# Attention score levels moved into the value products, one norm chain for four heads, and forget gate products among the samples' attention steps

## What was changed

In the samples' attention, the first two forget gate products are each cut in two: four of eight contraction steps stand before the window scores of a round, four behind them. The third stands between the transposes of the second round's probabilities and its values, the fourth behind the values. Their sigmoids go to free buffers first. In the HGRN2 group the value products carry levels 1 to 3 and 4 to 6 within them, level 7 follows the first gate product, and the keys' transposes and state sums stand between the gate products; the samples' value rows go to `HOLD`. The sums of squares of the four heads go to 32 partitions each of `HOLD`; one chain over 128 partitions makes the inverse norms of all heads, and four new pairs of matmuls with one row (`rows_of_norm`) spread them to 128 partitions. The rows of the output projection are taken one by one, with the memory's transposes between them.

```diff
     def sample_keys(rd):
         item("wkT", rd, 0)
         item("wkT", rd, 1)
+        item("hf", rd)
+        half("hf", 0, rd)
         item("Sw", rd)
         item("sPT", rd, 0)
         item("sPT", rd, 1)
+    for n in range(2):
+        chunk("hf", n)
     for b in range(4):
         item("skT", 0, b)
     sample_keys(0)
     for b in range(4):
         item("skT", 1, b)
     sample_keys(1)
-    for c in ("hf", "hq"):
-        for n in range(2):
-            by_feature(c, n)
-            if (c, n) == ("hf", 0):
-                item("nsum")
-            if (c, n) == ("hq", 0):
-                item("nT")
+    for h in (2, 3):
+        item("hf", h)
+        half("hf", 1, h % 2, key=("hf", h))
+    item("nsum")
+    for n in range(2):
+        by_feature("hq", n)
+        if n == 0:
+            item("nT")
     item("A", 0, 0)
     item("A", 0, 1)
     for n, c in enumerate(("hi0", "hi1")):
         chunk(c)
         item(c, "p")
-        item(c, "s")
         half(c, 0)
-        half(c, 1, key=(c, "s"))
-        item("A", n + 1)
+        half(c, 1)
+        for L in range(3 * n + 1, 3 * n + 4):
+            item("A", L)
     for m in range(HH):
         if m % 2 == 0:
             chunk("hg", m // 2)
         item("hg", m)
         half("hg", m // 2, m % 2, key=("hg", m))
-        item("A", m + 3)
-    item("A", 7)
+        if m == 0:
+            item("A", 7)
+        elif m < 3:
+            item("klT", 2 * m - 2)
+            item("klT", 2 * m - 1)
+        if m > 1:
+            item("dS", m - 2)
     for h in range(HH):
-        item("klT", h)
-    item("dS", 0)
-    item("dS", 1)
-    item("o", 0)
-    for h in range(HH):
-        if h + 1 < HH:
-            item("o", h + 1)
-        item("osum", h)
-    by_feature("wout", 0)
+        item("o", h)
+    chunk("wout", 0)
+    for m in range(2):
+        item("wout", m)
+        half("wout", 0, m)
     for n in range(2):
...
+            def forget_product(h):
+
+                ps, x = open_item(("hf", h)), splits[("hf", h // 2, h % 2)]
+                pe.wait_ge(sem("weights_lo"), x + 1)
+                for k in range(KT):
+                    for i, (pw, px) in enumerate(passes):
+                        for hf in range(2):
+                            last = mm(ps[:, hf * 512:hf * 512 + HALF], half_of((WH, WL)[pw], x)[:, k, :],
+                                      (OPH, OPL)[px][:, k, hf * HALF:(hf + 1) * HALF],
+                                      start=(k == 0 and i == 0), stop=(k == KT - 1 and i == 2), skip_group_check=True)
+                    if h < 2 and k in (0, KT - 1):
+                        last.then_inc(sem("half_used") if k else psum_full, 1)
+                    elif k == KT - 1:
+                        last.then_inc(psum_full, 1)
+                    yield
+
+            def rest(product):
+
+                for _ in product:
+                    pass
+
+            def window_scores_between(rd):
+
+                product = forget_product(rd)
+                for _ in range(4):
+                    next(product)
+                window_scores(rd)
+                rest(product)
+
             for b in range(4):
                 selected_keys_t(0, b)
             window_keys_t(0, 0)
             selected_scores(0)
             window_keys_t(0, 1)
-            window_scores(0)
+            window_scores_between(0)
             sample_probs_t(0)
             selected_keys_t(1, 0)
             selected_values(0)
@@ -1106,25 +1155,25 @@
             window_keys_t(1, 0)
             selected_scores(1)
             window_keys_t(1, 1)
-            window_scores(1)
+            window_scores_between(1)
             sample_probs_t(1)
+            rest(forget_product(2))
             selected_values(1)
             window_values(1)
-
-            for c in ("hf", "hq"):
-                for n in range(2):
-                    feature_major(c, n)
-                    if (c, n) == ("hf", 0):
-                        ps = open_item(("nsum",))
-                        pe.wait_ge(sem("nsa_sum"), 1)
-                        mm(ps[:, 0:SEQ], ones[:, :], SQN[:, 0:SEQ], start=True, stop=True).then_inc(psum_full, 1)
-                    if (c, n) == ("hq", 0):
-                        ps = open_item(("nT",))
-                        pe.wait_ge(sem("smp_normed"), 1)
-                        for r in range(NR):
-                            last = tr(ps[:, r * NSMP:(r + 1) * NSMP], orow[:, r * P:(r + 1) * P],
-                                      ident[0:NSMP, 0:NSMP])
-                        last.then_inc(psum_full, 1)
+            rest(forget_product(3))
...
+            def values_product(n):
+
+                name = f"hi{n}"
+                ps = open_item((name, "p"))
+                for m in range(2):
+                    x = splits[(name, m)]
+                    pe.wait_ge(sem("weights_lo"), x + 1)
+                    w = [half_of(T_, x, KH, 256) for T_ in (WH, WL)]
+                    for tt in range(QT):
+                        for k in range(KH):
+                            for i, (pw, px) in enumerate(passes):
+                                last = mm(ps[:, tt * 256:(tt + 1) * 256],
+                                          (OPH, OPL)[px][:, m * KH + k, tt * P:(tt + 1) * P], w[pw][:, k, :],
+                                          start=(m == 0 and k == 0 and i == 0 and tt % 2 == 0),
+                                          stop=(m == 1 and k == KH - 1 and i == 2), skip_group_check=True)
+                            if m == 0 and tt == 0 and k == 0:
+                                last.then_inc(psum_full, 1)
+                            if m == 1 and tt == QT - 1 and k == KH - 1:
+                                last.then_inc(sem("values_full"), 1)
+                            yield
+                    if n == 1 and m == 0:
+                        pe.wait_ge(sem("values_in"), 1)
+                    for k in range(KH):
+                        for i, (pw, px) in enumerate(passes):
+                            last = mm(values_smp(n), (OPH, OPL)[px][:, m * KH + k, SEQ:TOK], w[pw][:, k, :],
+                                      start=(m == 0 and k == 0 and i == 0),
+                                      stop=(m == 1 and k == KH - 1 and i == 2), skip_group_check=True)
+                        if k == KH - 1:
+                            last.then_inc(sem("half_used"), 1)
+                        yield
+
             level_scores(0)
-            for n, c in enumerate(("hi0", "hi1")):
-                token_major(c, [(c, "p"), (c, "s")])
-                level_scores(n + 1)
-            for m in range(HH):
-                split_product(("hg", m // 2, m % 2), open_item(("hg", m)), range(KT), OPH, OPL, nothing,
-                              True, True).then_inc(psum_full, 1)
-                level_scores(m + 3)
-
-            level_scores(7)
-            pe.wait_ge(sem("levels"), 15)
-            for h in range(HH):
+            for n, steps in enumerate(((20, 10, 10), (13, 13, 14))):
+                product = values_product(n)
+                for j, count in enumerate(steps):
+                    for _ in range(count):
+                        next(product, None)
+                    if j == 2:
+                        next(product, None)
+                    level_scores(3 * n + j + 1)
+
...
+            for m in range(HH):
+                split_product(("hg", m // 2, m % 2), open_item(("hg", m)), range(KT), OPH, OPL, nothing,
+                              True, True).then_inc(psum_full, 1)
+                if m == 0:
+                    level_scores(7)
+                elif m < 3:
+                    keys_to_rows(2 * m - 2)
+                    keys_to_rows(2 * m - 1)
+                if m > 1:
+                    state_sums(m - 2)
...
 
-                ps = open_item(("osum", h))
+                if h == 0:
+                    open_hold(("osum",))
+                    pe.wait_ge(sem("values_in"), 2)
                 pe.wait_ge(sem("o_squares"), h + 1)
                 for hf in range(2):
-                    last = mm(ps[:, hf * 512:hf * 512 + HALF], ones[:, :], hK[:, h, hf * HALF:(hf + 1) * HALF],
-                              start=True, stop=True)
-                last.then_inc(psum_full, 1)
+                    last = mm(HOLD[32 * h:32 * h + 32, hf * 512:hf * 512 + HALF], ones[:, 0:32],
+                              hK[:, h, hf * HALF:(hf + 1) * HALF], start=True, stop=True)
+                if h == HH - 1:
+                    last.then_inc(hold_full, 1)
+
+            def rows_of_norm(h):
+
+                open_hold(("rows", h))
+                pe.wait_ge(sem("hg_rstd"), 1)
+                for hf in range(2):
+                    last = mm(HOLD[:, hf * 512:hf * 512 + HALF], ones[32 * h:32 * h + 1, :],
+                              RSTD[32 * h:32 * h + 1, hf * HALF:(hf + 1) * HALF], start=True, stop=True)
+                last.then_inc(hold_full, 1)
...
+            first = {}
+
+            def out_rows(m, k):
+
```

(199 more changed lines are left out.)

88 lines of the change are left out of this document (45 added, 43 removed).

## The computation

```python
def hgrn2_scan(q, log_f, k, v, S0):
    ...
    def step(S, inp):
        qc, lfc, kc, vc = inp
        b = jnp.cumsum(lfc, axis=2)
        o_inter = jnp.einsum('bhtd,bhde->bhte', qc * jnp.exp(b), S)
        diff = b[:, :, :, None, :] - b[:, :, None, :, :]
        decay = jnp.exp(jnp.where(mask, diff, -jnp.inf))
        A = jnp.einsum('bhtd,bhsd,bhtsd->bhts', qc, kc, decay)
        o = o_inter + jnp.einsum('bhts,bhse->bhte', A, vc)
        bl = b[:, :, -1:, :]
        S = jnp.exp(bl[:, :, 0, :])[..., None] * S + jnp.einsum('bhsd,bhse->bhde', kc * jnp.exp(bl - b), vc)
        return S, o
    ...

def hgrn2_mix(hq, hf, hi, hg, lb, out_g, S0):
    B, T = hq.shape[:2]
    q = hq.reshape(B, T, HG_HEADS, HG_DK).astype(jnp.float32)
    z = hf.reshape(B, T, HG_HEADS, HG_DK).astype(jnp.float32)
    log_f = jnp.log(lb + (1.0 - lb) * jax.nn.sigmoid(z))
    k = (1.0 - lb) * jax.nn.sigmoid(-z)
    v = hi.reshape(B, T, HG_HEADS, HG_DV).astype(jnp.float32)
    o, S = hgrn2_scan(q, log_f, k, v, S0)
    o = rmsnorm(o, out_g.reshape(HG_HEADS, HG_DV))
    o = o * jax.nn.silu(hg.astype(jnp.float32).reshape(B, T, HG_HEADS, HG_DV))
    return o.reshape(B, T, HG_W).astype(hq.dtype), S
...
# x += W_out [ RMSNorm(NSA group) ++ HGRN2 group ]
```

## The kernel as it stood

| | |
|---|---|
| median of three runs | 1240.18 us (1234.5 to 1244.41) |
| the profiled execution, time | 1238.55 us |
| its span in the profile | 1236.7 us |
| TensorE busy (matmul) | 1166.2 us, 94% |
| VectorE busy | 560.9 us, 45% |
| ScalarE busy | 452.9 us, 37% |
| GpSimd busy | 351.5 us, 28% |
| TensorE's share of the chain that ended last | 83% |
| mean granted clock of TensorE | 0.973 |

### Its profile

One profiled execution on the slowest core, in us unless ns is written; L12 is line 12 of the kernel. 1 busy time (PEld: TensorE's weight loads), 2 busy tenths in 40 slices (PEclk: granted clock), 3 DMA queues, 4 the chain that ended last, 5 costly groups with the idle time before them and its releaser, 6 DMA issues.

```text
span 1236.7 us, 20712 instructions
## 1 busy us (share of the span) xinstructions
PE 1166.2 (94%) x9008; PEld 1040.8 (84%) x9008; DVE 560.9 (45%) x772; ACT 452.9 (37%) x751; POOL 351.5 (28%) x222
## 2 busy tenths in 40 slices
PE   6999899889889998899989998999999999999997
PEld 4998564455669998889989975989999999999997
DVE  4123224677345166587560252475554454422332
ACT  6224455666434224231343243134333333421111
POOL 0241210210214362225004300334443334444441
PEclk9999889989999999789999999999999999999999
DMA  5341430420612461203583335332323223222221
GB/s 183 100 139 44 145 120 1 136 69 2 225 53 70 137 193 46 77 1 113 194 294 115 137 137 179 98 99 69 103 69 103 78 94 101 71 94 90 68 91 73
DMA packets 91393, 130.13 MB, mean 105 GB/s; under 512 B 6676, under 2 KB 78728, under 8 KB 89000
## 3 DMA queue, kind: packets, MB, share of 16 engines
q1 hardware_dynamic: 83448, 101.71, 25.3%
q0 software_dynamic: 7856, 27.11, 6.5%
HBM read 120.38 MB, written 12.59 MB: 108 GB/s over the span
## 4 chain that ended last, share of the span: by engine, by line
PE 83%; DVE 7%; ACT 4%; DMA 2%; issue 2%; another core or an unknown queue 1%; SPq 0%; POOL 0%; DVEq 0%; ACTq 0%
PE ring L704 46%; PE ring L678 6%; PE hold L788 6%; PE ring L1156 3%; PE ring L688 2%; PE ring L886 2%; PE ring L897 1%; PE ring L1278 1%; PE hold L917 1%; PE ring L764 1%; PE ring L1360 1%; PE ring L1246 1%; PE ring L1341 1%; ACT arena L1672 1%; DVE weight_lo L599 1%
## 5 line engine op out<-in xcount | busy, mean ns | idle before, releaser
L599 POOL TENSOR_TENSOR weight_lo<-w_ring,weight_hi 128x1024 fp32r<-128x1024 f32 (+1 forms) x108 | 264.0, 2445 | 559.0 <-ACT weight_hi L1516 559.0
L1516 ACT ACTIVATE weight_hi<-w_ring 128x1024 fp32r<-128x1024 f32 (+1 forms) x135 | 140.4, 1040 | 406.6 <-PE ring L704 337.0
L704 PE MATMUL ring<-operand_hi,weight_hi 128*128 128x272 f32 (+1 forms) x1264 | 262.7, 289 | 3.4 <-DVE operand_lo L2675 1.7
L704 PE MATMUL ring<-operand_lo,weight_hi 128*128 128x272 f32 (+1 forms) x1264 | 260.8, 288 | 0.0
L704 PE MATMUL ring<-operand_hi,weight_lo 128*128 128x272 f32 (+1 forms) x1264 | 260.3, 287 | 0.0
L704 PEld LDWEIGHTS ring<-operand_hi,weight_hi 128*128 128x128 f32 (+1 forms) x1264 | 197.0, 188 | 7.9 <-issue 7.1
L704 PEld LDWEIGHTS ring<-operand_lo,weight_hi 128*128 128x128 f32 (+1 forms) x1264 | 197.3, 187 | 0.4
L704 PEld LDWEIGHTS ring<-operand_hi,weight_lo 128*128 128x128 f32 (+1 forms) x1264 | 197.2, 187 | 0.4
L1496 ACT ACTIVATE arena<-ring 128x1024 f32<-128x1024 f32 (+9 forms) x90 | 64.3, 722 | 108.6 <-PE ring L704 52.2
L788 PE MATMUL hold<-arena,w_ring 128*128 128x504 f32 (+1 forms) x192 | 76.5, 523 | 0.0
L2580 DVE TENSOR_TENSOR x_res<-x_res,ring 128x544 f32<-128x544 f32 x24 | 17.3, 720 | 129.0 <-PE ring L704 127.3
(11 more groups left out here) (393 smaller groups left out, 1906.3 us busy)
## 6 DMA issues: line engine op xcount, KB each, us to landing
w_ring<-in_w_in SPq DMA_DIRECT2D x13, 1024.0 KB, 6.1
w_ring<-in_ffn_w_gate SPq DMA_DIRECT2D x11, 1024.0 KB, 5.3
w_ring<-in_ffn_w_up SPq DMA_DIRECT2D x11, 1024.0 KB, 5.3
w_ring<-in_ffn_w_down SPq DMA_DIRECT2D x8, 1024.0 KB, 5.3
arena<-in_cache_mem_k SPq DMA_DIRECT2D x6, 1024.0 KB, 7.2
arena<-in_cache_mem_v SPq DMA_DIRECT2D x5, 1024.0 KB, 9.8
w_ring<-in_ca_wk SPq DMA_DIRECT2D x4, 1024.0 KB, 5.1
w_ring<-in_ca_wv SPq DMA_DIRECT2D x4, 1024.0 KB, 5.1
```

What stands on the lines that cost most here:

```text
L599: self.ops.tensor_tensor(half_of(WL, self.x, kk, cols), w, half_of(WH, self.x, kk, cols).bitcast(F32), ALU.subtract).then_inc(sem("weights ...
L704: last = mm(ps[0:cols, hf * 512:hf * 512 + HALF], half_of((WH, WL)[pw], x, KT, cols)[:, i, :], (xh, xl)[px][:, k, hf * HALF:(hf + 1) * HAL ...
L1516: fn(half_of(WH, y, kk, cols), w, COPY).then_inc(sem("weights_hi"), 1)
```

## On the chip

Run time went down by 0.91%.

| | before | changed |
|---|---|---|
| median | 1243.7 us (1229.59 to 1248.42, 12 runs) | 1229.13 us (1225.93 to 1232.26, 12 runs) |
| ratio to before | | 0.9909, 95% interval 0.9885 to 0.9934 |
| the profiled execution, time and span | 1238.55 us, 1236.7 us | 1230.32 us, 1228.2 us |
| mean granted clock of the profiled execution | 0.973 | 0.978 |

The change makes the kernel 0.9% faster, about 11 us, by the ratio. The two medians lie 14.6 us apart (a quotient of 0.988, just outside the interval); this text goes by the ratio. 1231 us was predicted.

The account below looks back on a forecast made before the run. TensorE was taken to bound the kernel, at 94% of the span. The terms 5 + 12 + 4 - 4 - 6 - 2.5 gave 8.5 us gained, so 1231 us, with 1217 to 1245 us in 8 of 10 cases.

Parts of the forecast that it names:

- The last level's place: Level 7 and the keys' transposes behind it: moved to where work covers them, their waits and low clock, about 12 us, go.
- New waits at levels 2 and 3 inside the value product: Levels 1 to 3 stand about 3.5 us apart in the first value product; levels 2 and 3 wait about 3 us each.
- The forget gate products in the samples' attention: Four products of about 6 us cover waits of window scores and transposed probabilities; 5 us gained, as ScalarE's exponential comes first.
- The clock of the output stage: Clock 0.50 at 535 us, perhaps 8 us lost; half expected to remain, as four outputs still run back to back.
- The spread of the norm: New matmuls spread the norm to 128 partitions, as many as one head's sum four times; about 4 us lost.
- the one chain and the rows one by one: The norm's single chain and the rows taken one by one leave 2 to 3 us lost, 2.5 in the sum.

## Looking back

### Why the prediction was right, and where its steps missed

Forecast were 8.5 us gained and 1231 us (1240.2 less 8.5 is 1231.7); measured were about 11 us (ratio 0.9909, interval 0.9885 to 0.9934) and 1229.13 us. The time was right in part by luck: steps that missed cancelled. By stretch of the program, one profile each, the forget gate products among the samples' attention gained 3.2 us where 5 were forecast, the new places of the levels 10.7 us where 6 were (12 less 6 of new waits), and the output stage lost 4.7 us where 2.5 were.

**The main cause.** TensorE waits less, and runs less at half clock, because two stages whose waits nothing covered now have products in them; the output stage gives part of it back. The largest saving is the levels'. The scores of a chunk are built from eight levels, each after VectorE has widened its operands. Before, level 7, the last, waited 3.48 us for VectorE and the keys' transposes behind it 2.45 us, and TensorE ran at half clock there, so that level 7's 32 matmuls took 7.09 us. Now level 7 stands behind the first gate product and takes 3.79 us without a wait. From level 0 to the end of the state sums the kernel takes 89.1 us where it took 99.8, and three kernels with this order gave 89.0 to 89.1.

The page "TensorE: Matmul & The Clock Gate" of the Trainium skill, in its Terms, puts the penalty of a throttled stretch at its length times the part of the pulses held back, so half of it at half clock. Level 7 agrees: half of its 7.09 us is 3.5 us, and it took 3.3 us longer than the 3.79 us at full clock.

The low clock's share was measured alone: the kernel before, with its order kept and spare matmuls in those two waits, ran at full clock there and was 0.55% faster (interval 0.26 to 0.84%), about 7 us (3 to 10). 4.0 us of it are seen at the place itself, in one profile each; where the rest of the low clock was avoided that profile doesn't show. The changed kernel's mean granted clock was 0.9798, against 0.9738 and 0.9717 for two sets of the kernel before; by the 0.89 us that went with 0.001 of clock, 5 to 7 us of the gain are the clock's, and 4 to 6 us are left at equal clock.

**What each part is worth in the whole kernel.** This is not what the stretches say. The forget products alone, without the levels and the norm, ran at 0.9947 (0.9922 to 0.9971), about 6.6 us gained; the levels with the norm alone ran at 0.9984 (0.995 to 1.0018), a gain that can't be told from none. With the forget products put back behind the attention the mean time of the changed kernel rose from 1229.0 to 1235.7 us, and with the levels and the norm left out it rose to 1235.7 us as well, though the sets of runs differ by 3 us in the kernel before. At equal clock, by the same estimate, the forget products are worth about 4 us, alone or on top, and the levels with the norm 0 to 1.5 us: what that part nets is chiefly the clock. Its 10.7 us are there at their place, and much of them is spent in the output stage, 51.7 us in the profile without the forget products and 47.1 with them, 42.4 before. Why the low clock of that stage was 20.5 us long in the one and 10.2 in the other stays open, and no kernel was run with the levels' new places and the old norm, which would price the levels by themselves.

**Step by step.**

- *The last level's place, 12 us gained.* Right in its mechanism and near in size at its place. Level 0 to the state sums gave 10.7 us in all, with nothing lost on the way.
- *New waits at levels 2 and 3 inside the value product, 6 us lost.* Wrong: level 2 waited for nothing, nor did level 3. The step took level 3's wait of 0.50 us behind a product of 6 us as the measure of every early widening. The trace of before shows why it is none: level 1's widening took two operations of 1.29 us, level 2's took 3.57 and 2.98 us, because GpSimd worked at the same time. In the new order GpSimd is idle during both, and they take 1.29 us an operation. With four spare GpSimd operations put beside level 1's widening, its two operations took 2.91 and 2.98 us, level 2 waited 2.57 us, the clock fell behind it, and the kernel went from 0.9909 to 0.9959 of before. The page "SBUF — State Buffer" of the Trainium skill, in "SBUF: two separate sides", calls the port pair that VectorE and GpSimd share an exclusive lock, taken also by a VectorE operation with two SBUF inputs against a GpSimd operation that reads SBUF. The trace agrees, on both sides: GpSimd's first operation ran 1.90 us, and VectorE's, begun 0.13 us behind it, ended 1.15 us after it; GpSimd's second and third, each begun during one of VectorE's, took 2.82 us, and its last 1.90 us again.
- *The forget gate products in the samples' attention, 5 us gained.* Right in sign and, for the whole kernel, near in size (about 6.6 us with this part alone); at the place itself it is less. The products fill the attention's waits: from the samples' first transposes to the last window values it takes 51.8 us with three products (18 us) within, where it took 43.0 without any. But behind the attention the four products had also covered a chain of ScalarE, VectorE, DMA and GpSimd: the samples' output is normalized over it, and the query weights are split. With only one product left there, TensorE waits 2.73 us for the samples' normalized rows and 2.27 us for a weight's low half, and 6.8 us of half clock follow. What remains is 3.2 us in the stretch, or 2.2 us with this part alone (93.2 us against 95.4). Where the rest of its worth arises the profiles don't settle.
- *The clock of the output stage, 8 us lost before, 4 of them gained.* Wrong. By the profile of before 13.6 us ran at half clock, so at most about 7 us were lost, and the stage went from 42.4 to 47.1 us. Before, VectorE's four norm chains in turn set the pace behind the head outputs: with only 6.8 us of half clock the stage still took 42.5 and 42.8 us, and TensorE waited 2.7 and 2.9 us for rows of VectorE that it had not waited for at the low clock. That holds for low clock late in the stage; with the forget products alone, where 10.2 us of it fell among the head outputs, the same program took 47.6 us. In the new order TensorE sets the pace, and every us of low clock counts: 47.1 us with 10.2 us of it, 51.7 us with 20.5, 49.6 us with 17.1, which less half of the low clock is 42.0, 41.5 and 41.1 us.
- *The spread of the norm, 4 us lost, and 2 to 3 us for the one chain and the rows one by one.* The size was near for the matmuls themselves, 1.15 us a head at full clock (four are 4.6 us). But they and their hand-overs stand where the clock falls: the third pair waits 0.81 us for the second head's multiply, and the last two take 1.93 and 2.18 us. Without them the stage took 38.2 us at full clock instead of 47.1, and the kernel 0.9819 of before, some 11 us under the changed one. The spread is the largest cost that the runs show, and about 5 of the 8.9 us are the low clock that comes with it.

The stretches don't add up to the ratio in every kernel. Their sum for the change (-3.2, -10.7, +4.7: -9.2 us) is within the ratio's interval, while the stretches of the forget products alone (-2.2, -0.9, +5.2 in its one profile) do not add up to its 0.9947; the mean clock of that profile was 0.971, of its executions 0.974.

### What to carry to other kernels

Before you count on work to fill a wait, ask what it covered where it stood: the products that filled the attention's waits uncovered 5 us of waits among the query products. A saving at one place is not yet a saving of the kernel: 10.7 us gained at the levels, with the new norm behind them, left no gain in the kernel's time that could be told from none (0.9984). TensorE's waits of 2.6 to 5 us here cost themselves and then a half clock behind them; look for these pairs, the wait and the window with the fallen clock, first, and check by filling the wait with spare matmuls what the clock alone is worth. A duration taken from one row holds for the neighbours that it had: look at what GpSimd does beside a VectorE operation before you carry the number to another place.

### What the runs showed of the hardware that was not expected

- Spare matmuls that just filled two waits of 3.5 and 2.5 us, with no work moved, made the kernel 0.55% faster; nearly twice as many gained nothing (0.999).
- The time of an execution followed its mean granted clock, 0.89 us for 0.001, over 114 executions in nine groups; executions of the kernel before spread from 1230.64 us at 0.979 to 1249.03 us at 0.969. A part worth 3 us can't be read from two single executions.
- VectorE's operations with both inputs in SBUF took 2.91 us instead of 1.29 while GpSimd worked, and GpSimd's of 128x1024 took 2.82 us instead of 1.90 when begun during one of them. The mean of GpSimd's four, 2.4 us, hides it.
- In the output stage the clock fell without any wait of TensorE: with the levels and the norm alone it was 0.50 from 500 to 505 us, among head outputs with matmuls of 4 columns, TensorE busy for all 5 us and for the 5 us before.
